# Float32 products with 128 stationary columns, dealt to the two column halves of the array

**Trace summary.** The page is one execution under the profiler, slowest core; times in us unless marked ns, Lnnn a source line. Parts: engine busy times, 40 slices in busy tenths (PEclk is TensorE's granted clock), DMA queues, the critical chain, the costliest instruction groups (busy, mean ns, idle before and its releaser), DMA issues.

```text
span 671.2 us, 16225 instructions; the slowest of 8 cores (661.3 to 671.2 us)
## 1 busy us (share of the span) xinstructions
PE 599.2 (89%) x6246; PEld 574.6 (86%) x6246; DVE 515.7 (77%) x1279; ACT 414.5 (62%) x1060; POOL 105.9 (16%) x307
## 2 busy tenths in 40 slices
PE   0999997999999998969976789879999999999993
PEld 0898997988998997958966788869999999999992
DVE  3788799899998789988899988766866666554544
ACT  5699778588688768647663655435655655333431
POOL 0246306240050500200300210001100000000120
PEclk9999999999999999998998989879999999999997
DMA  8762633422012430240225250137654545565521
GB/s 236 258 196 65 153 94 97 112 72 57 2 26 72 113 114 1 41 138 17 65 79 189 95 173 33 31 128 174 196 185 155 204 157 189 193 216 170 178 92 63
DMA packets 41801, 81.07 MB, mean 121 GB/s; under 512 B 21942, under 2 KB 23158, under 8 KB 40828
## 3 DMA queue, kind: packets, MB, share of 16 engines
q1 hardware_dynamic: 41724, 80.04, 38.9%
HBM read 76.28 MB, written 3.75 MB: 119 GB/s over the span
## 4 chain that ended last, share of the span: by engine, by line
PE 52%; DVE 26%; DMA 10%; issue 4%; ACT 4%; POOL 3%; SPq 1%; DVEq 0%; POOLq 0%; ACTq 0%
PE bank L1406 15%; PE bank L1407 14%; PE bank L1408 14%; DVE blk L1158 6%; DVE part L1157 5%; PE bank L1415 4%; DVE y L1028 3%; DMA blk<-n_dram 2%; DMA gb<-g_dram 2%; DVE R L1192 2%; DVE nm L1141 2%; DVE state L1202 1%; DMA t<-t_dram 1%; DMA xraw<-in_xg 1%; DMA w_raw<-in_w_up 1%
## 5 line engine op out<-in xcount | busy, mean ns | idle before, releaser
L1406 PE MATMUL bank<-xc,w_kv 128*128 128x256 f32 (+1 forms) x512 | 153.9, 301 | 18.2 <-DVE w_kv L1017 15.2
L1407 PE MATMUL bank<-xc,w_kv 128*128 128x256 f32 (+1 forms) x512 | 146.3, 286 | 0.0
L1408 PE MATMUL bank<-xc,w_kv 128*128 128x256 f32 (+1 forms) x512 | 146.2, 286 | 0.0
L1017 DVE TENSOR_TENSOR w_cut<-w_raw,w_cut 128x1024 fp32r<-128x1024 f32 x88 | 106.4, 1222 | 48.3 <-ACT w_cut L725 47.7
L725 ACT ACTIVATE w_cut<-w_raw 128x1024 fp32r<-128x1024 f32 x88 | 92.7, 1061 | 71.8 <-PE bank L1408 62.7
L1406 PEld LDWEIGHTS bank<-xc,w_kv 128*128 128x128 f32 x512 | 99.1, 193 | 22.0 <-DVE w_kv L1017 15.2
L1407 PEld LDWEIGHTS bank<-xc,w_kv 128*128 128x128 f32 x512 | 99.3, 194 | 0.0
L1408 PEld LDWEIGHTS bank<-xc,w_kv 128*128 128x128 f32 x512 | 99.0, 193 | 0.0
L1028 DVE SCALAR_TENSOR_TENSOR y<-line,taps,y 128x256 f32<-128x256 f32 x192 | 79.9, 486 | 2.0 <-ACT line L841 0.9
L1406 PE MATMUL bank<-h,w_cut 128*128 128x258 f32 x256 | 72.8, 284 | 0.9 <-DVE h L1359 0.8
L1406 PE MATMUL bank<-z,w_cut 128*128 128x258 f32 x256 | 72.4, 283 | 0.0
(11 more groups left out here) (312 smaller groups left out, 1372.9 us busy)
## 6 DMA issues: line engine op xcount, KB each, us to landing
w_raw<-in_w_up SPq DMA_DIRECT2D x32, 512.0 KB, 4.5
w_raw<-in_w_down SPq DMA_DIRECT2D x32, 512.0 KB, 3.5
xtok<-in_xt SPq DMA_DIRECT2D x16, 512.0 KB, 8.8
w_raw<-in_w_own SPq DMA_DIRECT2D x16, 512.0 KB, 5.5
xraw<-in_xg SPq DMA_DIRECT2D x6, 1024.0 KB, 6.7
gb<-g_dram SPq DMA_DIRECT2D x9, 512.0 KB, 4.8
y<-in_w_kv SPq DMA_DIRECT2D x8, 512.0 KB, 8.2
w_raw<-in_w_o SPq DMA_DIRECT2D x8, 512.0 KB, 4.1
```

Source lines behind the costliest of these rows:

```text
L1017: return dve.tensor_tensor(to, src, hi.bitcast(F32), ALU.subtract)
L1406: pe.matmul(out, wt[:, 1, k, :], xt(0, k), start=k == 0 and n == 0, stop=False, skip_group_check=True)
L1407: pe.matmul(out, wt[:, 0, k, :], xt(1, k), start=False, stop=False, skip_group_check=True)
L1408: last = pe.matmul(out, wt[:, 0, k, :], xt(0, k), start=False, stop=k == KT - 1, skip_group_check=True)
```

**Timings so far.**

| | us |
|---|---|
| median of 3 runs | 669.66 (667.89 to 671.88) |
| profiled execution, its own time | 672.94 |
| span of its slowest core (the other cores from 661.3) | 671.2 |
| TensorE matmul busy on that core | 599.2 (89%) |
| TensorE weight load busy | 574.6 (86%) |
| VectorE busy | 515.7 (77%) |
| ScalarE busy | 414.5 (62%) |

**Task.**

```python
kk = jnp.einsum('bnihd,bnjhd->bnhij', k_beta, k) * decay          # pairs of keys in a chunk
T  = lax.linalg.triangular_solve(eye + where(strict, kk, 0), eye) # inverse of a triangle
...
def step(S, inp):                                                 # chunk after chunk
    v_new = u_n - jnp.einsum('bhid,bhde->bhie', w_n, S)           # u_n, w_n contain T
    o = einsum(q_n, S) * exp(g_n) + einsum(qk_n, v_new)
    S = S * exp(g_last) + jnp.einsum('bihd,bhie->bhde', k_dec, v_new)
    return S, o
```

**Modification.** Each product of `by_head` becomes two, one for stationary columns 0 to 63 and one for 64 to 127, placed in the left and right column half of the array. The moving operand is sent for both. The rest of the diff only joins wrapped lines of the table `ORDER`, with the same numbers (later lines move up in the file).

```diff
                 def by_head(bank, lhsT, rhs):
                     for h in range(H):
-                        last = pe.matmul(by(bank, H)[:, h, :], lhsT(h), rhs(h), start=True, stop=True)
+                        for c in (0, P // 2):
+                            last = pe.matmul(by(bank, H)[c:c + P // 2, h, :], lhsT(h)[:, c:c + P // 2], rhs(h), start=True, stop=True,
+                                             tile_position=(0, c))
                     return last
```

More of the change, by code:

```diff
@@ L144 @@
         "squares": (140.01, 140.01, 140.01, 140.01, 140.01, 140.01, 140.01, 140.01),
-        "load": (176.03, 176.02, 175.01, 177.01, 185.01, 200.01, 199.02, 205.02, 206.02, 205.01, 206.01, 218.01, 219.01, 223.02,
[5 rows of a table removed]
+        "load": (176.03, 176.02, 175.01, 177.01, 185.01, 200.01, 199.02, 205.02, 206.02, 205.01, 206.01, 218.01, 219.01, 223.02, 218.02, 223.01, 227.01, 237.02, 236.02, 237.01, 236.01, 242.01, 244.01, 246.01, 250.01, 253.01, 258.01, 261.02, 261.01, 266.01, 267.01, 272.01, 273.01, 277.01, 283.01, 282.01, 285.01, 290.01, 291.01, 294.01, 298.01, 304.02, 304.01, 310.02, 310.01, 314.01, 315.01, 319.01, 321.01, 325.01, 331.02, 331.01, 333.01, 337.01, 341.01, 346.01, 345.01, 353.02, 353.01, 354.01, 359.01, 364.02, 364.01, 369.01, 368.01, 372.01, 374.01, 381.01, 380.01, 386.01, 390.01, 389.01, 392.01, 395.01, 398.01, 405.01, 404.01, 407.01, 414.01, 413.01, 416.01, 419.01, 422.01, 429.01, 428.01, 431.01, 438.01, 437.01),
         "own_consts": (209.01,),
@@ L160 @@
         "keep_scale": (4.01, 21.01),
-        "evacuate": (5.01, 5.04, 11.01, 12.01, 17.01, 22.02, 23.01, 24.01, 30.01, 30.02, 35.02, 36.01, 41.01, 42.02, 47.01, 48.01,
[4 rows of a table removed]
+        "evacuate": (5.01, 5.04, 11.01, 12.01, 17.01, 22.02, 23.01, 24.01, 30.01, 30.02, 35.02, 36.01, 41.01, 42.02, 47.01, 48.01, 51.01, 54.01, 57.01, 60.01, 63.01, 66.01, 70.02, 74.01, 77.01, 77.02, 82.01, 84.01, 89.02, 90.02, 95.01, 95.02, 100.01, 101.01, 105.01, 108.01, 111.01, 114.01, 117.01, 120.02, 125.01, 125.02, 130.02, 131.01, 135.02, 138.01, 142.02, 143.01, 148.03, 150.02, 152.01, 155.01, 160.01, 161.01, 165.02, 168.01, 171.01, 174.01, 176.01, 180.01, 184.02, 187.03, 189.01, 192.01),
         "project_ab": (5.03, 22.01, 39.03, 59.01, 89.03, 107.01, 140.01, 156.01),
@@ L168 @@
         "decay_rows": (15.01, 31.02, 50.01, 71.01, 96.01, 134.03, 149.02, 178.02),
-        "silu": (28.01, 38.01, 39.04, 68.01, 69.01, 86.01, 89.05, 99.01, 111.03, 129.01, 134.02, 158.01, 159.01, 181.01, 181.02,
-            206.03),
+        "silu": (28.01, 38.01, 39.04, 68.01, 69.01, 86.01, 89.05, 99.01, 111.03, 129.01, 134.02, 158.01, 159.01, 181.01, 181.02, 206.03),
         "key_squares": (29.01, 40.01, 70.01, 90.01, 120.01, 135.01, 162.03, 181.03),
@@ L173 @@
         "pair_exp": (33.01, 44.01, 73.01, 91.02, 122.01, 138.02, 167.01, 194.01),
-        "turn_v": (61.01, 91.03, 106.01, 118.02, 126.01, 136.01, 150.01, 165.01, 177.01, 181.04, 193.01, 201.01, 208.01, 215.02,
-            224.04, 233.03),
-        "turn_k": (64.01, 96.02, 113.01, 121.01, 133.02, 148.02, 162.04, 166.01, 180.02, 182.02, 198.02, 206.04, 208.03, 223.02,
[1 row of a table removed]
+        "turn_v": (61.01, 91.03, 106.01, 118.02, 126.01, 136.01, 150.01, 165.01, 177.01, 181.04, 193.01, 201.01, 208.01, 215.02, 224.04, 233.03),
+        "turn_k": (64.01, 96.02, 113.01, 121.01, 133.02, 148.02, 162.04, 166.01, 180.02, 182.02, 198.02, 206.04, 208.03, 223.02, 224.05, 239.03),
         "join1": (87.01, 94.01, 130.03, 146.01, 176.02, 182.01, 200.01, 220.02),
@@ L180 @@
         "join3": (89.04, 107.02, 134.01, 153.01, 179.01, 186.02, 206.02, 224.02),
-        "solve": (90.03, 97.01, 119.01, 130.01, 136.03, 149.01, 162.02, 173.01, 180.03, 187.01, 198.01, 206.01, 215.01, 224.03, 228.01,
-            233.05),
-        "cut": (181.05, 184.01, 185.01, 197.01, 201.02, 202.01, 203.03, 210.01, 210.02, 212.01, 215.04, 220.01, 223.04, 227.03, 227.04,
[5 rows of a table removed]
-        "own_evacuate": (196.01, 199.01, 202.02, 203.01, 209.01, 212.02, 212.03, 215.05, 221.01, 223.05, 224.01, 227.01, 233.01,
-            233.06, 236.01, 239.01),
+        "solve": (90.03, 97.01, 119.01, 130.01, 136.03, 149.01, 162.02, 173.01, 180.03, 187.01, 198.01, 206.01, 215.01, 224.03, 228.01, 233.05),
+        "cut": (181.05, 184.01, 185.01, 197.01, 201.02, 202.01, 203.03, 210.01, 210.02, 212.01, 215.04, 220.01, 223.04, 227.03, 227.04, 231.01, 233.04, 239.06, 240.01, 243.01, 247.01, 249.01, 253.01, 255.01, 258.01, 261.01, 265.01, 267.02, 270.02, 274.02, 276.01, 279.03, 282.02, 285.01, 288.02, 291.01, 295.02, 297.01, 301.02, 303.01, 307.02, 310.01, 312.02, 317.01, 318.01, 322.02, 324.01, 328.02, 330.01, 335.01, 338.02, 339.01, 342.02, 345.01, 349.02, 351.02, 354.01, 359.01, 361.02, 363.01, 366.01, 370.01, 372.01, 375.01, 378.01, 381.01, 384.01, 387.01, 390.01, 393.01, 396.01, 399.01, 402.01, 405.01, 408.01, 411.01, 414.01, 417.01, 420.01, 423.01, 426.01, 429.01, 432.01, 435.01, 438.01, 441.01, 444.01, 447.01),
+        "own_evacuate": (196.01, 199.01, 202.02, 203.01, 209.01, 212.02, 212.03, 215.05, 221.01, 223.05, 224.01, 227.01, 233.01, 233.06, 236.01, 239.01),
         "own_silu": (208.02,),
@@ L201 @@
         "own_sum": (244.01, 246.01, 250.01, 252.01, 262.01, 262.02, 263.01, 264.01),
[L202 to L207, removed]
+        "square_relu": (267.01, 270.01, 273.01, 277.01, 279.01, 282.01, 286.03, 288.01, 292.02, 294.01, 298.01, 300.01, 304.01, 306.01, 309.01, 312.01, 315.01, 319.01, 321.01, 325.01, 327.01, 331.01, 333.01, 336.01, 340.01, 342.01, 346.01, 348.01, 351.01, 355.02, 357.01, 360.01),
+        "z_cut": (268.01, 271.01, 274.01, 279.02, 286.01, 286.02, 287.01, 292.01, 294.02, 295.01, 300.02, 301.01, 305.01, 307.01, 313.01, 315.02, 316.01, 321.02, 322.01, 327.02, 328.01, 333.02, 334.01, 338.01, 343.01, 343.02, 348.02, 349.01, 355.01, 360.02, 361.01, 365.01),
         "down_sum": (418.01, 418.02, 433.01, 433.02, 434.01, 439.01, 450.01, 455.01),
@@ L219 @@
         "diagonals": (3.01, 18.02, 30.02, 42.02, 73.01, 95.02, 135.01, 147.01),
-        "evacuate": (5.01, 5.02, 11.01, 12.01, 15.01, 18.01, 22.01, 24.01, 27.01, 30.01, 35.02, 35.03, 40.02, 42.01, 45.01, 48.01,
[3 rows of a table removed]
+        "evacuate": (5.01, 5.02, 11.01, 12.01, 15.01, 18.01, 22.01, 24.01, 27.01, 30.01, 35.02, 35.03, 40.02, 42.01, 45.01, 48.01, 48.01, 48.01, 48.01, 48.01, 48.01, 48.01, 48.01, 48.01, 48.01, 48.01, 48.01, 48.01, 48.01, 48.01, 48.01, 48.01, 48.01, 48.01, 48.01, 48.01, 48.01, 48.01, 48.01, 48.01, 48.01, 48.01, 48.01, 48.01, 48.01, 48.01, 48.01, 48.01, 48.01, 48.01, 48.01, 48.01, 48.01, 48.01, 48.01, 48.01, 48.01, 48.01, 48.01, 48.01, 48.01, 48.01, 48.01, 48.01),
         "ab_tok": (6.01, 23.01, 40.01, 63.01, 90.01, 119.01, 140.01, 161.01),
-        "convolve": (7.01, 21.01, 24.02, 27.02, 31.01, 38.01, 43.01, 50.01, 56.01, 63.02, 75.01, 79.01, 86.02, 88.02, 91.03, 96.02,
-            108.01, 111.01, 123.01, 125.01, 127.01, 132.02, 138.01, 144.01, 156.01, 158.01, 169.01, 172.01, 176.02, 180.04, 194.02,
-            200.01),
+        "convolve": (7.01, 21.01, 24.02, 27.02, 31.01, 38.01, 43.01, 50.01, 56.01, 63.02, 75.01, 79.01, 86.02, 88.02, 91.03, 96.02, 108.01, 111.01, 123.01, 125.01, 127.01, 132.02, 138.01, 144.01, 156.01, 158.01, 169.01, 172.01, 176.02, 180.04, 194.02, 200.01),
         "sums_copy": (12.02, 30.03, 49.01, 68.01, 95.01, 130.02, 147.02, 176.01),
@@ L230 @@
         "scale_pairs": (36.01, 46.01, 85.01, 93.01, 134.01, 141.01, 171.01, 196.01),
-        "eliminate": (55.01, 58.01, 59.01, 61.01, 64.01, 66.01, 68.02, 70.01, 72.01, 73.02, 77.01, 78.01, 98.01, 99.01, 99.02, 100.01,
[4 rows of a table removed]
+        "eliminate": (55.01, 58.01, 59.01, 61.01, 64.01, 66.01, 68.02, 70.01, 72.01, 73.02, 77.01, 78.01, 98.01, 99.01, 99.02, 100.01, 101.02, 102.01, 103.01, 103.02, 105.01, 106.01, 107.01, 111.02, 112.01, 114.02, 117.02, 118.01, 119.02, 120.01, 120.03, 121.01, 122.02, 122.03, 122.04, 122.06, 148.02, 149.01, 150.02, 161.02, 162.01, 164.01, 166.01, 176.03, 177.02, 178.02, 178.03, 181.01, 181.02, 181.04, 182.01, 186.01, 186.02, 188.01, 190.02, 192.01, 194.01, 200.02, 201.01, 202.02, 206.01, 206.02, 206.03, 209.01, 211.01, 214.01, 215.01, 215.03),
@@ L236 @@
         "join1": (86.01, 90.03, 129.01, 130.01, 175.01, 180.01, 198.01, 219.02),
         "join2": (88.01, 96.01, 132.01, 148.01, 178.01, 184.01, 202.01, 223.01),
-        "read_state": (89.01, 92.01, 114.01, 122.05, 135.02, 143.01, 155.01, 168.01, 180.02, 185.01, 197.01, 204.01, 212.02, 219.01,
-            227.06, 233.02),
+        "read_state": (89.01, 92.01, 114.01, 122.05, 135.02, 143.01, 155.01, 168.01, 180.02, 185.01, 197.01, 204.01, 212.02, 219.01, 227.06, 233.02),
         "join4": (90.02, 117.01, 134.02, 160.01, 180.03, 193.01, 213.01, 227.04),
-        "update_state": (91.02, 101.01, 122.01, 131.01, 140.02, 150.01, 163.01, 177.01, 181.03, 190.01, 200.03, 208.02, 215.05, 227.02,
-            229.04, 256.01),
@@ L243 @@
```

(25 more changed lines are left out.)

**Estimate beforehand.** Until about 460 us an alternation of chunk product, its reading by ScalarE or VectorE, and VectorE elimination was taken to bind; even streaming plus edges on 30 calls gave 669.7 + 4 = about 673.5 us, between 668 and 682 us.

**Outcome.** The kernel now needs 0.84% more time.

The changed kernel took 675.17 us in the median (673.27 to 677.15), the kernel before 669.27 us beside it (667.89 to 671.88); slow executions, among them two of the kernel before (681.67 and 701.25 us) that lift its median over all runs to 670.77 us, are left out of this and of every comparison below. The means of the two kernels, 675.2 and 669.6 us, differ by 5.6 us: the ratio is 1.0084 with a 95% interval of 1.005 to 1.0119, slower by 0.84%.

What follows compares the result with a forecast made beforehand.

Steps and rivals of the forecast that it cites:

- The halves overlap, so streaming stays even: In a helper call both column halves work at once, so doubled instructions at half width again need about 0.89 us.
- The cost sits at the edges of a call: What the change adds in the helper is entering and leaving the halves, 0.1 to 0.15 us on each call.
- The size per call, 0.1 to 0.15 us: TensorE time added to each helper call for entering and leaving the halves: 0.1 to 0.15 us.
- two readings of products on small parts: Sixteen 64 by 64 products: 0.61 us against 0.44 us; two full products behind quarters: 0.23 us apart, usually 0.12 us.
- What reaches the end, 30 of 68 calls at that price, the rest absorbed by TensorE's idle time: About 30 helper calls lie on the path, costing 3 to 4.5 us; TensorE's idle time before 460 us mostly absorbs others.
- The sum of 4 us: Whole-kernel total of the added edge cost on the path: 669.7 + 4 = about 673.5 us.
- The way to the other side, a smaller first load that saves 0.04 us a call: Helper's smaller weight loads hide completely, first half starts sooner: about 0.04 us saved a call, kernel ending at 668.5 us.

**Why the prediction was right in direction and range, and which steps missed.**

The change made the kernel 0.84% slower (interval 1.005 to 1.0119), 675.17 us against 669.27 us; the forecast was 673.5 us, slower by 0.6%, within 668 to 682 us. The main cause is the change of the array's layout on the way into and out of each call of the helper: in the trace a call between whole-array work costs 0.28 to 0.33 us more than before, and only 0.04 us of that lies inside the call.

**The halves overlap, so streaming stays even: right.** Sixteen matmuls in two halves take 0.82 us from first to last start. Eight on the whole array take 0.78 us behind other whole-array work, and 0.88 us from idle or behind products on parts of the array. The even pace hangs on the order: with all left halves ahead of all right halves a call took 1.31 us and the kernel 688.17 us in one run, 19.3 us over the kernel before.

**The cost sits at the edges of a call: right, and it is the main cause.** With the products left whole and only one tiny product on half of the array put ahead of each call, the kernel took 683.87 us against 668.89 us, 2.2% slower: changes of layout alone do it. With four changes per call in place of two, and half of the extra instructions, it took 698.92 us. With quarters of the columns, 32 instructions per call in place of 16 and no more changes, it took 672.73 us, not slower than the change itself. Counted from the shapes of the matmuls, one execution changes layout 135 times before, 212 times after, 199 times with quarters, 260 times with the tiny product and 396 times with four changes per call; over the kernel before these cost 5.6, 4.1, 15.0 and some 30 us. Where the parts of a call overlap, more changes take more time, whatever the number of instructions. The time does not follow in proportion: it is some 0.07 us per added change in the first two and 0.12 us in the other two. Behind whole-array work a matmul on the whole array starts 0.12 us after the one ahead of it, with weights loaded meanwhile; the first one in another layout starts 0.21 us after it, together with its own weight load.

The Trainium skill, "TensorEngine Tiling (Array Packing)", Key Properties, says that changing the tiling mode, not just the tile, drains TensorE. The trace agrees as far as a wait can show it: 0.20 us pass from the last projection's start to the call's first weight load, where a load otherwise starts with the matmul ahead of it. The same section says that different tiles can load weights and multiply in parallel; the 32 quarter instructions in 0.81 us agree.

**The size per call, 0.1 to 0.15 us: the step that missed.** With whole-array work on both sides a call costs about 0.32 us between projections: 0.09 us ahead of it, 0.04 us inside and 0.19 us on the two projections behind it (0.23 us before, 0.42 us after). In front of transposes the last term is 0.15 us. The estimate had gone by two readings of products on small parts: 0.17 us that sixteen of them took over the even pace, and 0.23 us, against a usual 0.12 us, between the two projections behind such a product. The second is no measure of the edge: behind a call on the whole array the second projection already follows the first by 0.20 us, and the change adds 0.02 us to it. What the change adds is ahead of the first projection, which starts 0.20 us behind the last product in place of 0.03 us. That is close to the 0.17 us of the first reading, and the way in, 0.09 and 0.04 us, comes on top; the forecast for both ways together was below the first reading alone.

**What reaches the end, 30 of 68 calls at that price, the rest absorbed by TensorE's idle time: too little.** By the rough sum of the trace, the calls together cost TensorE 8.3 us, which is 0.12 us per call in the mean over all 68. This lies inside the forecast of 0.1 to 0.15 us by luck: it is the mean of calls between whole-array work, which cost about twice the forecast, of calls with such work on one side only, which cost 0.13 us, and of calls with none beside them or directly behind another call, which pay nothing or gain. On 30 calls it would make 3.7 us. Measured were 5.6 us, or 68% of the 8.3 us, where 30 of 68 is 44%; so more of the cost reached the end than 30 calls of mean cost would bring. Whether more calls lie on the path, or the 30 are the dear ones, no run separates. In the other kernels it was 62% with the tiny product (15.0 of 24.3 us), 72% with four changes per call (30 of 41.8 us), and about half with quarters (4.1 of 8.4 us) and with all left halves first (19.3 of 36.8 us). The larger part of the cost, 5.8 of 8.3 us, falls on the projections and transposes behind the calls. A likely reason that so little was absorbed, argued and not tested, is that TensorE runs its steps in a fixed order and is busy about 90% of the time from 50 to 460 us (83% to 97% by stage), so that a late projection delays the next step of the chunk. The sum of 4 us came near 5.6 us because the mean cost of a call was met by luck and the part of it that reached the end was taken too small by a third.

**The way to the other side, a smaller first load that saves 0.04 us a call:** it is there (0.06 us), but only in the calls that start from idle or behind products on parts of the array, and the edge behind the call, 0.15 to 0.19 us in front of whole-array work, outweighs it.

Not settled is how much of the 5.6 us each kind of call pays; no run split them by kind. The granted clock explains nothing of it: it was 0.976 in the mean of all cores after the change (profiled and timed runs), 0.973 in the profiled run before it and 0.975 in 13 further runs of the kernel before.

**What to carry to other kernels.**

A product that filled the array took the same time here in halves (0.82 against 0.78 us for four heads), so there was nothing to gain, and the way in and out came on top. Price a change of layout from the trace by the single starts, from the last matmul of one layout to the second of the other, against the distance that the same instructions have without the change; count how many the program makes, and put products of one layout next to each other. On an engine with a fixed order that was busy about 90% of the time, half to three quarters of such a cost reached the end here. Where a cost differs by a call's neighbours, sum it kind by kind: a mean that happens to fit hides both the dear calls and the free ones.

**What the runs showed of the hardware.**

- Between whole-array work, the way from the whole array into halves costs TensorE 0.13 us in these float32 products (0.09 ahead of the call, 0.04 inside), the way back 0.15 us in front of transposes and 0.19 us in front of projections. Two matmul instructions with only two moving columns in another layout, between projections and whole products, cost 0.40 us with both changes.
- TensorE started matmuls out of the program's order across column halves: with eight left-half matmuls ahead of eight right-half ones, the first right-half matmul started 5 ns behind the fifth left one, with three left ones still to come. The reach was three matmuls, not the whole call. This is one run, and the halves are told apart by the pace of the starts alone.
- In two halves the starts come in pairs 7 ns apart, every 0.109 us; in one half alone singly every 0.109 us; on the whole array every 0.109 to 0.112 us. Narrower stationary operands streamed no faster.
- The weight load of 64 columns takes 137 ns in the records, of 128 columns 192 ns. The difference shows where no load can go ahead, from idle or behind products on parts of the array: the call's second instruction in a half starts 0.16 us after the first, on the whole array 0.21 us.
